# An encoder layer on eight cores: q weights in two halves, convolution weights and exponent table before attention

**Profile.** One profiled execution on the slowest core, in us unless ns is written; L12 is line 12 of the kernel. 1 busy time (PEld: TensorE's weight loads), 2 busy tenths in 40 slices (PEclk: granted clock), 3 DMA queues, 4 the chain that ended last, 5 costly groups with the idle time before them and its releaser, 6 DMA issues.

```text
span 1350.5 us, 27581 instructions; the slowest of 8 cores (1344.0 to 1350.5 us)
## 1 busy us (share of the span) xinstructions
PE 1278.8 (95%) x9704; PEld 721.9 (53%) x9704; DVE 594.1 (44%) x1621; ACT 534.8 (40%) x1439; POOL 319.5 (24%) x434
## 2 busy tenths in 40 slices
PE   1599999999999999999999899999999999999997
PEld 1365555555654565565445655555655456666443
DVE  0354676567226322223473466665822632222125
ACT  1444776545216411113352377764621641111013
POOL 1103444410336100001221155441023610000121
PEclk9999999999999999999999999999999999999999
DMA  9917544578651533864528354547433163444223
GB/s 164 214 42 144 114 97 95 111 203 158 125 94 33 94 67 72 155 150 104 126 109 158 74 115 102 109 94 204 89 63 64 32 125 63 74 81 88 44 59 125
DMA packets 36403, 143.07 MB, mean 106 GB/s; under 512 B 7401, under 2 KB 9449, under 8 KB 26533
## 3 DMA queue, kind: packets, MB, share of 16 engines
q0 software_dynamic: 12432, 83.65, 35.1%
q1 hardware_dynamic: 23837, 57.67, 15.0%
HBM read 193.56 MB, written 11.40 MB: 152 GB/s over the span
## 4 chain that ended last, share of the span: by engine, by line
PE 84%; DMA 4%; DVE 4%; ACT 3%; issue 3%; POOL 2%; DVEq 0%; ACTq 0%; POOLq 0%
PE psum_all L791 24%; PE psum_all L738 18%; PE psum_all L809 11%; PE psum_all L630 9%; PE psum_all L491 5%; PE psum_all L649 5%; DMA wsl<-wg 4%; PE psum_all L576 3%; PE psum_all L760 2%; PE psum_all L592 2%; DVE hT L1238 2%; PE psum_all L561 1%; PE psum_all L498 1%; ACT arena L849 1%; POOL arena L1785 1%
## 5 line engine op out<-in xcount | busy, mean ns | idle before, releaser
L791 PE MATMUL psum_all<-hT,wsl 128*128 128x384 bf16 x2112 | 345.4, 326 | 3.1 <-ACT hT L859 1.5
L791 PEld LDWEIGHTS psum_all<-hT,wsl 128*128 128x128 bf16 x2112 | 205.8, 98 | 140.8 <-issue 6.0
L1576 DVE TENSOR_TENSOR arena<-psum_all,arena 128x384 bf16<-128x384 f32 x132 | 73.4, 558 | 257.0 <-PE psum_all L791 245.6
L809 PE MATMUL psum_all<-wsl,arena 128*128 128x512 bf16 x792 | 172.9, 379 | 0.0
L1093 ACT ACTIVATE arena<-psum_all 128x384 bf16<-128x384 f32 x132 | 64.5, 494 | 259.1 <-PE psum_all L791 256.0
L1732 POOL TENSOR_TENSOR arena<-arena 128x384 bf16<-128x384 f32 (+2 forms) x152 | 123.1, 831 | 145.6 <-DVE arena L1353 145.6
L301 POOL DMA_DIRECT2D wsl<-wg x68 | 38.2, 562 | 495.8 <-PE psum_all L791 238.9
L938 ACT ACTIVATE arena<-arena 128x193 f32<-128x193 f32 x288 | 127.6, 445 | 69.3 <-DVE arena L1346 69.2
L630 PE MATMUL psum_all<-hT,wsl 128*128 128x416 bf16 (+2 forms) x768 | 145.7, 336 | 0.0
L738 PE MATMUL psum_all<-hT,wsl 128*128 128x384 bf16 x768 | 140.5, 326 | 2.8 <-ACT arena L1026 2.2
L738 PE MATMUL psum_all<-arena,wsl 128*128 128x384 bf16 x768 | 140.5, 325 | 0.0
(11 more groups left out here) (131 smaller groups left out, 1319.7 us busy)
## 6 DMA issues: line engine op xcount, KB each, us to landing
wsl<-wg POOLq DMA_DIRECT2D x68, 1024.0 KB, 10.4
arena<-xp SPq DMA_DIRECT2D x34, 512.0 KB, 10.9
wsl<-wd POOLq DMA_DIRECT2D x8, 1408.0 KB, 10.4
yp<-arena SPq DMA_DIRECT2D x16, 512.0 KB, 2.6
arena<-arena SPq DMA_DIRECT2D x64, 78.2 KB, 2.2
arena<-arena SPq DMA_DIRECT2D x64, 78.2 KB, 2.1
arena<-arena SPq DMA_DIRECT2D x64, 78.1 KB, 2.2
arena<-arena SPq DMA_DIRECT2D x64, 78.1 KB, 3.0
```

Source lines behind the costliest of these rows:

```text
L791: m = nc.tensor.matmul(ps[:, 0:384], lhsT=v[:, kc, c0:c0 + 128], rhs=self.hT[:, kc, n0:n1], start=(kc == 0), stop=(kc == 7))
L809: m = nc.tensor.matmul(bank[t][:, :], lhsT=self.actT[:, 11 * kh + kc, 128 * t:128 * t + 128], rhs=v[:, kc, :], start=(kh == 0 and kc == 0) ...
L1576: i = nc.vector.tensor_tensor(out=self.actT[:, 2 * gi + fc, n0:n1], in0=self.bank(key)[:, 0:384], in1=self.sgs[turn % 2], op=ALU.mult)
```

**Starting point.**

| what | value |
|---|---|
| times of three runs | 1351.78, 1446.39, 1564.85 us (median 1446.39) |
| profiled execution, its own time | 1352.03 us |
| its span, slowest core (all cores) | 1350.5 us (1344.0 to 1350.5) |
| TensorE busy | 1278.8 us, 95% |
| VectorE, ScalarE, GpSimd busy | 594.1, 534.8, 319.5 us |
| chain that ended last | TensorE 84%, DMA 4%, VectorE 4%, ScalarE 3% |
| weight fetches of 1024 KB (as landed) | 68, median 10.4 us from issue to landing |

**Reference program.**

```python
h = rmsnorm(x) * (1 + scale1) + shift1
q, k, v, glu_in, gates = split(h @ w_in)
A = sliding_window_attention(q, k, v)      # 16 heads of 64, 4 kv heads, bands of 192 keys, bias and sinks
z = glu_a * sigmoid(glu_g)
B = swish(layernorm(depthwise_conv(z, width=31))) @ w_conv_out
x = x + gate1 * ((sigmoid(g_a) * (A @ w_attn_out) + sigmoid(g_b) * B) @ w_out)
x = x + gate2 * swiglu(rmsnorm(x) * (1 + scale2) + shift2)
y = rmsnorm(x)
```

**Modification.** The first q group of pass 0 is fetched in two transfers, and its values are laid out in memory as two halves of 256 columns each; the first two blocks of q wait for the first transfer alone. The two first convolution weights of a pass are built within the projections, at places named "taps" in their order. ScalarE runs one exponent of a small constant into an unused tile at the end of its projections, before it waits for the transposed key cache.

```diff
--- before.py
+++ after.py
@@ allocate
         self.epsT = sb("epsT", [128, 1], F32)
+        self.unused = sb("unused", [128, 1], F32)
         self.stat = sb("stat", [128, 3, 32], F32)
         self.modrow = sb("modrow", [5, 512], F32)[:, :]
         self.identf = sb("identf", [128, 128], F32)[:, :]
@@ -284,6 +285,18 @@
         self.pe.wait_ge(self.sig(f"w_landed{n % 3}"), n)
         return self.wsl[n % 3][:, 0:kc * cols].rearrange("p (k c) -> p k c", k=kc)
 
+    def q_weight(self, s, i):
+
+
+        if i >= 4:
+            return self.weight(s, "q1"), (i - 4) * 128
+        if s == 0 and i < 2:
+            self.pe.wait_ge(self.sig("q0_landed"), 0)
+        else:
+            self.weight(s, "q0")
+        w = self.wsl[self.w_index[(s, "q0")] % 3]
+        return w[:, 2048 * (i // 2):2048 * (i // 2) + 2048].rearrange("p (k c) -> p k c", k=8), (i % 2) * 128
+
     def slot_used(self, s, name, signal, key):
 
         self.slot_last[self.w_index[(s, name)]] = (signal, key)
@@ -298,6 +311,10 @@
             out, src = self.wsl[n % 3][:, :], self.wd[int(name[2:])]
         else:
             out, src = self.wsl[n % 3][:, 0:4096], self.wg[SHARED_GROUPS.index(name)]
+        if (s, name) == (0, "q0"):
+            first = self.sig("q0_landed")
+            self.nc.gpsimd.dma_start(out=out[:, 0:2048], in_=src[:, 0:2048]).then_inc(first.sem, first.count(0, 16))
+            out, src = out[:, 2048:4096], src[:, 2048:4096]
         self.nc.gpsimd.dma_start(out=out, in_=src).then_inc(landed.sem, landed.count(n, 16))
 
     def load_after(self, s, name):
@@ -349,9 +366,10 @@
             order = x(1, 2, 3) + n(1, 2, 3) + x(0)
             order += q(0, 0) + n(0) + x(4) + q(1, 0) + x(5) + n(4) + k(0) + x(6) + n(5) + v(0, 1) + x(7) + n(6) + v(2, 3) + n(7)
             order += q(0, 1) + x(8) + q(1, 1) + x(9) + n(8) + k(1) + n(9) + [("constants", 0, 0)] + v(4, 5, 6, 7)
-            order += q(0, 2) + q(1, 2) + k(2) + v(8, 9)
+            order += q(0, 2) + q(1, 2) + [("taps", 0, 0)] + k(2) + [("taps", 1, 0)] + v(8, 9)
         else:
-            order = [i for h in range(2) for bi in range(3) for i in q(h, bi)] + [i for bi in range(3) for i in k(bi)] + v(*range(NT))
+            order = [i for h in range(2) for bi in range(3) for i in q(h, bi)] + [i for bi in range(3) for i in k(bi)]
+            order += v(0, 1, 2, 3) + [("taps", 0, 0)] + v(4, 5, 6) + [("taps", 1, 0)] + v(7, 8, 9)
         return order + [("kn", t, 0) for t in self.new_key_tiles(s)]
 
     def conv_blocks(self):
@@ -503,10 +521,10 @@
             key = (kind, s, i, bi)
             if kind == "n":
                 self.pe_norm1_tile(s, i)
-            elif kind in ("x", "constants"):
+            elif kind in ("x", "constants", "taps"):
                 pass
             elif kind == "q":
-                wide(key, self.weight(s, f"q{i // 4}"), (i % 4) * 128, *NB_Q[bi], self.sig(other(i + bi) + "_proj"))
+                wide(key, *self.q_weight(s, i), *NB_Q[bi], self.sig(other(i + bi) + "_proj"))
                 if bi == 2 and i % 4 == 3:
                     self.slot_used(s, f"q{i // 4}", done, key)
             elif kind == "k":
@@ -914,6 +932,8 @@
             elif kind == "v" and other(i) == "act" and i not in self.new_key_tiles(s):
                 act.wait_ge(mm, key)
                 self.act_copy(self.Vt[:, i, :], self.bank(key)[:, 0:256], done, key)
+
+        self.nc.scalar.activation(out=self.unused[:, :], in_=self.epsT[:, :], func=AF.Exp)
         act.wait_ge(mm, ("kc", s, 0))
         if s == 1:
             for n in range(2):
@@ -1285,6 +1305,12 @@
                             self.dve_mod(q, gi)
             elif kind == "constants":
                 self.dve_constants()
+            elif kind == "taps":
+                if s == 1:
+                    for n in range(2):
+                        dve.wait_ge(self.sig(f"y_stored{n}"), 8 - n)
+                    dve.wait_ge(self.sig("dve_down"), ("y", 0, 8))
+                self.dve_taps(s, i)
             elif kind == "n":
                 self.dve_norm1_finish(s, i)
             elif kind == "q" and other(i + bi) == "dve":
@@ -1330,8 +1356,6 @@
             for n in range(2):
                 dve.wait_ge(self.sig(f"y_stored{n}"), 8 - n)
             dve.wait_ge(self.sig("dve_down"), ("y", 0, 8))
-        for c in range(2):
-            self.dve_taps(s, c)
 
         def minimum(n):
 
@@ -2004,7 +2028,7 @@
 
 def by_partition(w, k):
 
-    return w.reshape(k, 128, 512).transpose(1, 0, 2).reshape(128, k * 512)
+    return w.reshape(k, 128, -1).transpose(1, 0, 2).reshape(128, -1)
 
 
 def prep_inputs(x_prompt, x_sample, cache_k, cache_v, cache_conv, c_prompt, c_sample, rel_table,
@@ -2039,6 +2063,7 @@
     rows = np.concatenate([np.arange(64 * hd, 64 * hd + 64) for pair in CHUNK_HEADS for hd in pair])
     groups = weight_groups(f(w_ada)[0], f(w_in)[0], f(w_attn_out)[0][rows], f(w_conv_out)[0], f(w_out)[0], f(w_ffn_up)[0], rows)
     wg = np.stack([by_partition(groups[name], 8) for name in SHARED_GROUPS])
+    wg[SHARED_GROUPS.index("q0")] = np.concatenate([by_partition(q, 8) for q in np.split(groups["q0"], 2, axis=1)], axis=1)
     w_dn = f(w_ffn_down)[0]
     wd = np.stack([by_partition(w_dn[1408 * (g % 2):1408 * (g % 2) + 1408, 512 * (g // 2):512 * (g // 2) + 512], 11) for g in range(4)])
     shared = dict(vecs=f(vecs), bgt=f(bgt), fg=fg, biasg=biasg.reshape(128, -1), ident=ident, taps=f(taps), eye4=eye4, wg=f(wg), wd=f(wd))
```

**Forecast.** The prediction took TensorE to bound the kernel, before and after. It counted 1.7 and 2.0 us at the two attention stages and nothing for the split fetch: 3.7 us off 1352.03 us, giving 1348 us, range 1342 to 1354.

**Outcome.** The edit hardly moved the run time (-0.33%).

The changed kernel took 1347.78 us, the kernel before beside it 1353.74 us (medians of eight executions each). The ratio of the times is 0.9967, 95% interval 0.9957 to 0.9977: 3.1 to 5.8 us less, 4.5 us at the middle. The span of the profiled execution, on the slowest core, went from 1350.5 to 1346.3 us.

The account below looks back on a forecast made before the run.

Parts of the forecast that it names:

- The chain at the heads: Start of both attention stages: moving convolution weights and table load earlier shortens the chain to the first transposes, counted 1.7 and 2.0 us.
- TensorE can take back only what it waits: Attention stage heads: TensorE's gain is limited to its waits of 2.4, 1.2, 0.9 and 0.8 us, 5.3 us over both stages.
- nearly full clock: Whole kernel: the profile page shows TensorE granted nearly full clock throughout, while it works through 95% of the span.
- What the split saves is waited out there, so I count it as nothing: First projections: two q blocks start early, but the k projection still waits for the kv weights, so the gain counts as nothing.
- the forecast's 4: First q projection: the first half of the weight columns lands some 4 us sooner, so two of four blocks start early.
- land no sooner: k projection: kv weights land no sooner, as the queue carries the same bytes; TensorE already idles 3.07 us there.
- its slower case: Split queue or a held bank delays kv weights or v blocks by 5 us more than gained: 1353 us.
- No new stall from the moved work: Projections, where the work moves: VectorE and ScalarE mostly wait for TensorE and five banks give slack, so no new stall.

**Why the prediction was right, and which terms were not.**

The forecast of 1348 us, 3.7 us below the kernel before, held: the measured time was 1347.78 us and 4.5 us less than the kernel before (3.1 to 5.8). The main cause is the one it named, work that VectorE and ScalarE did at the head of each attention stage while TensorE waited. With that work moved ahead and the q weights still in one fetch, the kernel was 5.3 us faster in the mean of its cores; the exponent table alone brought 4.4 us. But two terms of the sum were wrong, a gain of some 2 us left out and a loss of 1.5 us put at nothing. They nearly cancelled, so that the time was met so closely is luck.

- **The chain at the heads (forecast 1.7 and 2.0 us): about right.** From the first scores to the first transposes the first stage went from 9.88 to 8.45 us (1.4 us) and the second from 9.71 to 7.54 us (2.2 us). Of these the table, loaded ahead alone, gave 1.34 and 1.27 us, as long as the load in the trace (1.28 us). The Trainium skill (ScalarE: Activation LUTs, What ACT_TABLE_LOAD costs) gives about 1.28 us for the load and 1.38 us more for a drain; here the load agrees, and moving it gained nothing like the further 1.38 us. The convolution weights built ahead added 0.09 us in the first stage and 0.90 us in the second: VectorE's first minimum came 0.60 us behind the start of the last pair of matmuls of its scores and now comes 0.41 us behind it in the first stage, 1.38 and 0.48 us behind the four matmuls in the second.
- **"TensorE can take back only what it waits": wrong.** That step counted four waits, 5.3 us together, and not what follows them. On the profiled core only 3.2 us of them went, yet the heads and what follows them gave 5.6 us in the mean of the cores. Behind the head of the second stage, the way from the first transposes to the first convolution block went from 29.33 to 27.74 us though no wait of TensorE was taken out there. 16 of its matmuls took 3.26 us before and 1.91 us after, with a granted clock of 0.90 and 1.00 over the stretch. Filling the waits with 14 matmuls that nobody reads, and changing nothing else, gave 27.72 us there and made the kernel before 1.1 us faster in the mean of the cores. So the waits cost TensorE its clock, and some 1.1 to 1.6 us more than they last. The Trainium skill (TensorE: Matmul & The Clock Gate, Part 1) says that activity is what releases the lower of two clocks; this trace agrees, as the granted clock of the stretch was 1.00 with the waits filled. In the first stage the way went from 28.66 to 28.25 us, as two of the eight cores had lost their clock there before and none after. The forecast read nearly full clock off the page of the profile, whose 40 slices are too coarse to show falls this short (0.994 in the mean of that core).
- **"What the split saves is waited out there, so I count it as nothing": wrong, it costs 1.5 us.** "There" is the wait of the k blocks for their weights, kv, which come through the same queue. Alone, the fetch of the first q weights in two parts made the kernel before 0.15% slower, 1.5 us in the mean of the cores. The first half does land sooner, by 3.4 us for the forecast's 4, and the first q block starts 2.2 us earlier. But the step took it that the kv weights "land no sooner", and the sum left out that they can land later: issued no later, they took 23.6 us to land instead of 21.9, and the k blocks start at 63.4 us instead of 61.9 (means of the cores). The forecast named this delay, but only for its slower case, with 5 us; at 1.5 us it was smaller than the gain. What makes the queue slower was not tested. That the second q group also ran at the lower clock (6.7 to 8.2 us for 5.36) costs nothing of its own: with TensorE kept busy ahead of it, it took 5.36 us and the k blocks waited for kv instead.
- **No new stall from the moved work: right.** From the first v block to the end of the projections it takes 39.6 us before and 39.8 after in the first pass, 10.48 us before and after in the second.

Together, in the mean of the cores: 5.3 us gained with the early work alone, 1.5 us lost with the two-part fetch alone, 3.8 us net if the two simply add, inside the 3.1 to 5.8 us of the result. Some 0.3 us of the gain lies in the second feed-forward stage, in every kernel with the early table load; what makes it was not found.

**What to carry to other kernels.**

A short wait of TensorE at the head of a stage can cost more than its length. Look at the granted clock and at the duration of equal matmuls behind it, and move what other engines can do earlier (table loads, constants) into the stage where they wait for TensorE. When the queue ahead of a stage is full, fetching the first piece in two parts starts the first block sooner but helps nothing if the last piece sets the next one, and the later pieces can come later for it. Where the slowest core changes from run to run, compare stages over all cores, as the profiled core alone can show the wrong sign.

**What the runs showed of the hardware that was not expected.**

- Behind waits of 0.87, 1.06 and 1.51 us TensorE's clock fell to its lower level in the second pass, on all eight cores of the profiled execution before (granted clock 0.90 from 758 to 775 us on each); in the kernel with the table loaded ahead alone, which waits 0.88 and 1.36 us there, the 16 matmuls that had taken 3.26 us took 1.91. With the two-part fetch alone, whose waits there are as long as before, they took 1.91 us on three cores and 2.94 to 3.55 on five, so the same waits do not cost the clock each time.
- One fetch of 1024 KB cut in two of 512 KB, with the same bytes, made its last part and the following groups of the same queue land some 1.5 us later, with 272 more packets under 8 KB. The Trainium skill (DMA: Bandwidth & Descriptors, Bandwidth) advises transfers of 1 MiB and more; the direction agrees here.
- 14 matmuls whose result nobody reads, put into TensorE's waits at the head of the second attention stage, made the kernel 0.13% faster (ratio 0.9987, interval 0.9978 to 0.9996).
